# A seventeenth 1 MB weight slot, and later keys, in an eight-core transformer layer

### What is the reference?

```python
h = rmsnorm(x, attn_norm)
q, k, v, xr, yr = split(h @ w_in)                       # w_in 2048 x 5120
q, k = rmsnorm(q per 64), rmsnorm(k per 64)             # 8 heads, two halves each
o_attn = rmsnorm((softmax(q1 k1 + bias, masked) - lam * softmax(q2 k2 + bias, masked)) @ v)
h_rnn = linear_scan(gates(causal_conv(xr)))             # width 1024
o_rnn = rmsnorm(h_rnn * gelu(yr))
x = x + concat(o_attn, o_rnn) @ w_out                   # 2048 x 2048
x = x + cross_attention(rmsnorm(x), rmsnorm(mem))       # xq, xk, xv: 2048 x 512, xo: 512 x 2048
g, u = split(rmsnorm(x) @ w_gate_up)                    # 2048 x 11264
out = x + (silu(g) * u) @ w_down                        # 5632 x 2048
```

### What does the change do?

Memory below the slots is packed 3.1 KB tighter and the work area is laid out anew relative to `WORK`; that makes room for one more slot. Ten R slots are open from the start before, eleven after; R13 opens at chunk 133 and not at 121; R16 takes over what R10 was. To share memory: the mask `barred` takes the place of `valid`; the sums of squares of x stay in x_sqs; the squares of the keys (`key_sq`) lie where the recurrent branch had its buffers, so they wait for its end (`h_ready`), and the normalisation, the transposes and the scores of the first four heads move 7 chunks later. The second read of the bias on GpSimd moves behind the powers of k1 and r.

```diff
@@ -141,7 +141,7 @@
 SCAN_C = [c + HALF for c in GATE_C]
 Q_C = [LAST[f"q{i}"] + 3 for i in range(2)]
-KEY_LAG = [4, 2]
+KEY_LAG = [11, 2]
 KT_C = [LAST[f"k{i}"] + 9 + KEY_LAG[i] for i in range(2)]
 Y_C = LAST["yr1"] + 3
 QK_C = [KT_C[0] + 2, KT_C[0] + 4, Q_C[1] + 4, Q_C[1] + 6]
@@ -185,10 +185,12 @@
-PLACES = {**{f"R{n}": 64 + 8 * n for n in range(10)}, "R10": 196.875, "R11": 180.75, "R12": 188.75, "R13": 144, "R14": 204.875, "R15": 212.875,
-          "W0": 16, "W1": 24, **{f"X{n}": 32 + 8 * n for n in range(4)}}
-OPENS = {**{f"R{n}": -1 for n in (0, 1, 2, 3, 4, 5, 6, 7, 14, 15)}, "R8": LAST["xr0"] + 4, "R9": LAST["xr0"] + 4,
-         "R10": GATE_C[1] + HALF, "R11": OT_C[1] + 1, "R12": OT_C[1] + 1, "R13": KMT_C + 1,
+WORK = 140.875
+PLACES = {**{f"R{n}": 60.875 + 8 * n for n in range(10)}, "R10": WORK + 56.875, "R11": WORK + 32.75, "R12": WORK + 40.75,
+          "R13": WORK + 4, "R14": WORK + 64.875, "R15": WORK + 72.875, "R16": WORK + 48.875,
+          "W0": 12.875, "W1": 20.875, **{f"X{n}": 28.875 + 8 * n for n in range(4)}}
+OPENS = {**{f"R{n}": -1 for n in (0, 1, 2, 3, 4, 5, 6, 7, 10, 14, 15)}, "R8": LAST["xr0"] + 4, "R9": LAST["xr0"] + 4,
+         "R16": GATE_C[1] + HALF, "R11": OT_C[1] + 1, "R12": OT_C[1] + 1, "R13": XQ_C + 2,
          **{n: LAST["xv"] for n in ("W0", "W1", "X0", "X1", "X2", "X3")}}
 HALVED = [("xr0", 0), ("d1", KF // KT // 2 - 1)]
@@ -313,50 +315,52 @@
             accs = sb("accs", [P, 2, NB])
...
-            valid, barred, share = sb("valid", [P, S]), sb("barred", [P, S]), sb("share", [P, 2])
+            valid, share = sb("valid", [P, S]), sb("share", [P, 2])
+            barred = valid
...
-            sums = sb("sums", [P, KT * S])
...
-        tok, tok_sq = at(144, "tok", [P, TB, NB]), at(148, "tok_sq", [P, TB, NB])
...
-        kT, kmT = at(156, "kT", [P, 4, S]), at(156, "kmT", [P, XH, M])
...
-        q_sq, y_sum = at(168, "q_sq", [P, 4, 2 * T]), at(168, "y_sum", [P, 2, T])
...
-        x_sqs = at(188.875, "x_sqs", [P, KD, S])
-        oT = at(176.75, "oT", [P, KD, T])
-        v, lg = at(180.75, "v", [P, TB, NB]), at(184.75, "lg", [P, 2, 2, S])
...
-        os, os_sq, y_sq = at(191.75, "os", [P, 2, 2 * P]), at(193.75, "os_sq", [P, 2, P]), at(194.75, "y_sq", [P, RT, T])
...
+        def work(kb, name, shape):
+            return at(WORK + kb, name, shape)
...
+        kT, kmT = work(8, "kT", [P, 4, S]), work(8, "kmT", [P, XH, M])
...
+        q_sq, y_sum, sums = work(20, "q_sq", [P, 4, 2 * T]), work(20, "y_sum", [P, 2, T]), work(20, "sums", [P, KT * S])
...
+        tok_sq = work(22, "tok_sq", [P, TB, NB])
...
+        two_w, os_sq = work(26, "two_w", [P, 2, 2, T]), work(27, "os_sq", [P, 2, P])
...
+        x_sqs = work(40.875, "x_sqs", [P, KD, S])
+        oT, v, key_sq = work(28.75, "oT", [P, KD, T]), work(32.75, "v", [P, TB, NB]), work(32.75, "key_sq", [P, TB, NB])
+        lg, aT = work(36.75, "lg", [P, 2, 2, S]), work(40.75, "aT", [P, 2, 2, TB, T])
+        os, y_sq = work(42.75, "os", [P, 2, 2 * P]), work(42.75, "y_sq", [P, RT, T])
...
@@ -452,7 +456,7 @@
                         sp.wait_ge(x_sq, KC)
                         sp.wait_ge(x_own, 2)
                         sp.wait_ge(xres_ready, 1)
-                    if slot == "R10":
+                    if slot == "R16":
                         b, r = AUX[("gate", RT - 1)]
                         sp.wait_ge(aux_done[b], r + 1)
@@ -462,7 +466,7 @@
                         sp.wait_ge(aux_done[b], r + 1)
                     if slot == "R13":
-                        b, r = AUX[("kmt", 1)]
+                        b, r = AUX[("xs",)]
                         sp.wait_ge(aux_done[b], r + 1)
                     if slot[0] in "WX":
@@ -590,15 +594,15 @@
             mask(0)
             powers("q0")
             mask(1)
-            powers("k0")
+            powers("k0", "k1")
+            pool.wait_ge(y_squared, 1)
+            fold(y_sq, RT, y_sum, y_summed)
+            powers("r")
             b, r = AUX[("qk", 1)]
             pool.wait_ge(aux_free[b], r + 1)
             read_bias(1)
-            powers("k1")
-            pool.wait_ge(y_squared, 1)
-            fold(y_sq, RT, y_sum, y_summed)
-            powers("r", "o0", "q1")
+            powers("o0", "q1")
             for j in range(KC):
                 add_squares(j, tok_sq, 2, mem_sq, mem_added)
             powers("o1", "mem", "xk")
@@ -714,11 +718,10 @@
                     mm = pe.matmul(to[0:H, 0:ROW], rel[:, :], onehot[:, :], start=True, stop=True)
                 if kind in ("xss", "mss"):
                     pe.wait_ge(sums_ready, 1 if kind == "xss" else 2)
-                    halves = 2 if kind == "xss" else 1
+                    of = [x_sqs[:, 0, :], x_sqs[:, 1, :]] if kind == "xss" else [sums[:, 0:S]]
                     for b in range(TB):
-                        for h in range(halves):
-                            mm = pe.matmul(to[:, b:b + 1], sums[:, h * S + b * P:h * S + (b + 1) * P], over[:, 0:1],
-                                           start=h == 0, stop=h == halves - 1)
+                        for h, part in enumerate(of):
+                            mm = pe.matmul(to[:, b:b + 1], part[:, b * P:(b + 1) * P], over[:, 0:1], start=h == 0, stop=h == len(of) - 1)
                 if kind == "own":
                     pe.wait_ge(rs_ready, FACTORS["x"][2])
@@ -901,7 +904,10 @@
             def square_tok(g):
                 for b, r in BANKS[g]:
                     act.wait_ge(acc_free[b], r + 1)
-                act.activation(tok_sq[:, :, :], tok[:, :, :], ACT.Square).then_inc(tok_squared, 1)
+                if g == "k0":
+
+                    act.wait_ge(h_ready, 2)
+                act.activation((tok_sq if g == "xk" else key_sq)[:, :, :], tok[:, :, :], ACT.Square).then_inc(tok_squared, 1)
             def to_accs(g, scale):
@@ -1216,10 +1222,6 @@
                     dve.tensor_scalar(dc(C_SUB), col("da_subln"), 1.0 - LAMBDA_INIT, None, ALU.mult)
                     dve.tensor_scalar(dc(C_KG), col("da_k_norm"), col("da_q_norm"), DH ** -0.5, ALU.mult, ALU.mult)
                     dve.tensor_scalar(dc(C_XKG), col("xk_norm"), col("xq_norm"), XD ** -0.5, ALU.mult, ALU.mult)
-                if c == 9:
-
-                    dve.wait_ge(small_in, 32)
-                    dve.tensor_scalar(barred[:, :], valid[:, :], MASKED, -MASKED, ALU.mult, ALU.add).then_inc(barred_ready, 1)
                 if c == 10:
                     dve.wait_ge(spl_ready, 1)
@@ -1263,6 +1265,11 @@
                     dve.wait_ge(own_ready, 1)
                     dve.tensor_copy(ss[:, 0:1], to[:, 0:1]).then_inc(free, 1)
                 if c in BIASED_C:
+                    if c == BIASED_C[0]:
+
+                        dve.wait_ge(x_masked, 2)
+                        dve.wait_ge(small_in, 32)
+                        dve.tensor_scalar(barred[:, :], valid[:, :], MASKED, -MASKED, ALU.mult, ALU.add).then_inc(barred_ready, 1)
                     dve.wait_ge(bias_in, 32 * (BIASED_C.index(c) + 1))
                     dve.wait_ge(barred_ready, 1)
                     dve.tensor_tensor(bias[:, :, :], bias[:, :, :], barred[:, :].unsqueeze(1).broadcast_to([P, 4, S]), ALU.add)\
@@ -1272,7 +1279,7 @@
                 dve.wait_ge(tok_squared, ("k0", "k1", "xk").index(name) + 1)
                 a, k, _ = FACTORS[name]
-                dve.tensor_reduce(ss[:, a:a + k], tok_sq[:, :, :].rearrange("p b (h n) -> p (b h) n", n=n), AX, ALU.add)\
+                dve.tensor_reduce(ss[:, a:a + k], (tok_sq if name == "xk" else key_sq)[:, :, :].rearrange("p b (h n) -> p (b h) n", n=n), AX, ALU.add)\
                    .then_inc(dve_s, mine.one())
                 dve.wait_ge(dve_s, mine.n)
                 add_eps(name, 1.0 / n)
@@ -1464,8 +1471,7 @@
                     if n == 3:
                         dve.wait_ge(x_added, 3)
                     to, a, b, k = ((0, 0, 4, 4), (8, 8, 12, 4), (0, 0, 8, 4), (0, 0, 2, 2))[n]
-                    dst = x_sqs[:, to:to + k, :] if n < 3 else sums[:, :].rearrange("p (k t) -> p k t", k=2)
-                    dve.tensor_tensor(dst, x_sqs[:, a:a + k, :], x_sqs[:, b:b + k, :], ALU.add)\
+                    dve.tensor_tensor(x_sqs[:, to:to + k, :], x_sqs[:, a:a + k, :], x_sqs[:, b:b + k, :], ALU.add)\
                        .then_inc(x_added if n < 3 else sums_ready, 1)
                 if c == SS2_C + 4:
                     mean(("ss2",), "x2")
```

More of the change, by code:

```diff
@@ L319, in build @@
             diag, sm = sb("diag", [T, T]), sb("sm", [P, 2, 8])
-            sums = sb("sums", [P, KT * S])
-        w_hi = at(16, "w_hi", [P, RING, KT, NB], F32R)
-        xT = at(32, "xT", [P, KD, XW], F32R)
+        w_hi = at(12.875, "w_hi", [P, RING, KT, NB], F32R)
+        xT = at(28.875, "xT", [P, KD, XW], F32R)
         raw = {s: at(kb, f"raw_{s}", [P, 2 * KT, NB]) for s, kb in PLACES.items()}
         w_lo = {s: at(kb, f"w_lo_{s}", [P, 2 * KT, NB], F32R) for s, kb in PLACES.items()}
-        srcT = at(128, "srcT", [P, KD, S])
```

(40 more changed lines are left out.)

### What does the profiler show before the change?

How to read it: one execution, slowest core, us unless ns; L and a number is a source line. 1 busy time by engine, 2 the same in 40 slices (tenths; PEclk the granted TensorE clock), 3 DMA queues, 4 the chain that set the end, 5 groups by cost and what they waited for, 6 DMA issues and landing times.

```text
span 631.0 us, 6357 instructions; the slowest of 8 cores (622.5 to 631.0 us)
## 1 busy us (share of the span) xinstructions
PE 563.1 (89%) x2530; PEld 299.2 (47%) x2530; DVE 172.3 (27%) x267; ACT 188.1 (30%) x312; POOL 56.8 (9%) x71
## 2 busy tenths in 40 slices
PE   2999999999999999999999999999996776777675
PEld 1776666766666666565743433343431221222121
DVE  2695466485524862134111000000000000000000
ACT  3845684756417662234120100101100000000000
POOL 3030030302301320012002000000000000000000
PEclk9999999999999999999868888888899999999999
DMA  8999999998687899999899999999999999999995
GB/s 242 312 339 339 332 311 333 329 326 263 205 269 246 269 319 316 341 321 333 279 316 335 327 349 342 344 325 324 341 342 339 333 336 334 340 338 338 341 334 196
DMA packets 29093, 198.71 MB, mean 315 GB/s; under 512 B 3288, under 2 KB 4184, under 8 KB 5768
## 3 DMA queue, kind: packets, MB, share of 16 engines
q1 hardware_dynamic: 27792, 195.38, 93.2%
q0 software_dynamic: 752, 2.27, 1.5%
q10 hardware_dynamic: 520, 0.66, 0.3%
HBM read 197.38 MB, written 0.92 MB: 314 GB/s over the span
## 4 chain that ended last, share of the span: by engine, by line
PE 67%; DMA 29%; SPq 1%; ACT 1%; DVE 1%; POOL 1%; issue 1%; DVEq 0%; ACTq 0%
PE acc L678 29%; DMA raw_R<-in_w_gate_up 16%; DMA raw_R<-in_w_down 11%; PE acc L666 10%; PE acc L668 9%; PE acc L667 9%; PE aux L691 3%; DMA raw_R<-in_w_in 2%; PE acc L691 2%; PE aux L702 1%; PE aux L745 1%; PE aux L762 1%; PE aux L770 1%; SPq L495 1%; PE aux L746 1%
## 5 line engine op out<-in xcount | busy, mean ns | idle before, releaser
L678 PE MATMUL acc<-raw_R,x2T 128*64 128x512 f32 x544 | 138.9, 658 | 20.1 <-DMA raw_R<-in_w_gate_up 20.1
L666 PE MATMUL acc<-w_hi,xT 128*128 128x512 f32 x256 | 107.1, 418 | 12.6 <-DVE xT L1188 12.6
L668 PE MATMUL acc<-w_hi,xT 128*128 128x512 f32 x256 | 102.0, 398 | 0.0
L667 PE MATMUL acc<-w_lo_R,xT 128*128 128x512 f32 x256 | 101.9, 398 | 0.0
L1507 DVE TENSOR_TENSOR w_lo_R<-raw_R,w_hi 128x1024 fp32r<-128x1024 f32 x63 | 80.2, 1285 | 77.9 <-ACT w_hi L1163 77.6
L678 PEld LDWEIGHTS acc<-raw_R,x2T 128*64 128x64 f32 x544 | 39.9, 148 | 107.7 <-issue 79.7
L1163 ACT ACTIVATE w_hi<-raw_R 128x1024 fp32r<-128x1024 f32 x63 | 64.5, 1049 | 13.0 <-DMA raw_R<-in_w_in 8.2
L666 PEld LDWEIGHTS acc<-w_hi,xT 128*128 128x128 f32 x256 | 49.2, 192 | 39.4 <-issue 26.7
L1478 DVE TENSOR_TENSOR hT<-gate,acc 128x256 f32<-128x256 f32 x11 | 4.6, 422 | 221.5 <-ACT gate L1137 221.5
L1132 ACT ACTIVATE accs<-acc,rs 128x512 f32<-128x512 f32 x22 | 15.1, 688 | 144.5 <-PE acc L678 144.5
L668 PEld LDWEIGHTS acc<-w_hi,xT 128*128 128x128 f32 x256 | 49.2, 192 | 11.3
(11 more groups left out here) (193 smaller groups left out, 415.6 us busy)
## 6 DMA issues: line engine op xcount, KB each, us to landing
raw_R<-in_w_gate_up SPq DMA_DIRECT2D x64, 1024.0 KB, 32.5
raw_R<-in_w_in SPq DMA_DIRECT2D x39, 1024.0 KB, 22.9
raw_R<-in_w_out SPq DMA_DIRECT2D x16, 1024.0 KB, 7.3
raw_X<-in_w_gate_up SPq DMA_DIRECT2D x16, 1024.0 KB, 32.3
raw_R<-in_w_down SPq DMA_DIRECT2D x15, 1024.0 KB, 33.6
raw_W<-in_w_gate_up SPq DMA_DIRECT2D x8, 1024.0 KB, 31.2
raw_R<-in_xk_w SPq DMA_DIRECT2D x4, 1024.0 KB, 6.3
raw_R<-in_xv_w SPq DMA_DIRECT2D x4, 1024.0 KB, 10.8
```

The source lines that it names most:

```text
L666: pe.matmul(to, x_h, hi[:, k, :], start=first, stop=False)
L667: pe.matmul(to, x_h, lo[:, k, :], start=False, stop=False)
L668: mm = pe.matmul(to, x_l, hi[:, k, :], start=False, stop=last)
L678: mm = pe.matmul(bank(g)[k * T:(k + 1) * T, :], stationary(g, tiles[n]), raw_of(c)[:, k, :], start=i == 0, stop=n >= len(tiles) - KT)
```

### How fast was the old version?

| | before |
|---|---|
| time, median of 3 runs | 627.43 us (627.03 to 673.16) |
| time of the profiled execution | 632.87 us |
| its span, slowest core | 631.0 us (cores 622.5 to 631.0) |
| busy: PE, DVE, ACT, POOL | 563.1, 172.3, 188.1, 56.8 us |
| moved by DMA | 198.71 MB, mean 315 GB/s |
| GB/s in the 40 slices, slices 9 to 14 (126 to 221 us) | 326 263 205 269 246 269 |
| the same, slices 17 to 21 (252 to 331 us) | 321 333 279 316 335 |
| PE busy in 50 to 300 us | 50.0, 50.0, 49.9, 50.0, 48.7 of 50 us each |
| PE busy in 450 to 600 us | 41.1, 35.0, 33.0 of 50 us each |
| one chunk of an own-row group (4 matmuls), chain of waits | 1.01 us |

### Did it help?

The edit cost 1.2% of the run time.

The changed kernel took 635.36 us, median of 4 runs (633.63 to 654.54), beside 627.61 us for the kernel before (median of 4). The ratio is 1.0117, with a 95% interval of 1.0089 to 1.0146: 1.2% slower, or 5.6 to 9.2 us, where +1.5 us had been forecast. The one run of each that lies far above the rest was disturbed and is left out of the ratio.

The account below looks back on a forecast made before the run. TensorE was taken to set the pace early and the weight stream from about 316 us to the end; -3.0 us (slot) + 4.5 us (TensorE idle) = +1.5 us, so 629.0 us, range 624.3 to 633.0.

Parts of the forecast that it names:

- What bounds the kernel: TensorE without real gaps from 50 to 300 us; the weight stream near 340 GB/s from about 316 us to the end.
- The idle stretch: Before y at chunk 58, TensorE waits for the bank ScalarE empties at its chunk 61: idle some 4.5 us.
- Its price: The idle stretch delays the xv projection and everything after it: +4.5 us in the sum.
- The slot's worth: Seventeenth slot opens at the cross-attention scores; its 1.05 MB fits the stream's hole at 308 to 316 us: -3.0 us.
- The sum: Whole kernel: -3.0 + 4.5 = +1.5 us, no change by the bound; 629.0 us expected.
- The strongest way to slower: k1's transposes and two probability transposes, crowded into chunks 64 to 66, stall TensorE repeatedly: 642 us (over 2% slower: 0.03).

### Why was the prediction wrong?

The kernel became 1.2% slower (5.6 to 9.2 us) because one copy on ScalarE now waits for a step of TensorE that had been moved behind it. The change also delays the work on the keys by 7 weight chunks, which puts the transposes of the first keys, k0, at chunk 57; the copy of the second keys, k1, into the same buffer is at ScalarE's chunk 57 and must wait for them, where ScalarE otherwise runs four chunks ahead. It then needs 5 us to catch up before it frees the bank that TensorE wants next. TensorE stands idle 4.38 us and runs at 1.2 GHz for about 8 us behind that. From the gate steps of the recurrence to the first pv step (probabilities by values) of the attention it took 132.8 us where it had taken 124.3. With only the later keys put into the kernel before, it was 1.4% slower and that stretch 132.9 us; with the whole change kept and this one copy placed behind ScalarE's copies of the transposed keys (kT) the stretch was 124.5 us, and the kernel was 0.2 and 0.5% faster than before in two measurements.

Point by point:

- **What bounds the kernel**, that TensorE sets the pace up to the xv projection and the stream of weights from there to the end: held. What is lost at 150 to 165 us comes through to the end: with only the later keys the stretch was 8.6 us longer, and the spans of the cores with an undisturbed clock (a mean over 0.98) 8.1 us.
- **The idle stretch**, forecast from ScalarE's rows as some 4.5 us of TensorE waiting for kT at the y step (behind chunk 58, it turns the gate input yr of the recurrent branch into yT): held, 4.38 us, in the place and by the chain of ScalarE's operations that had been named. One word was off: the bank that kT must free is one of the two aux banks, and not an accumulator bank.
- **Its price**: this is the step that failed. The prediction said that TensorE "stands idle for some 4.5 us" and put those 4.5 us into the sum as all that the held copy costs. The term measured 8.5 us. What was left out is that TensorE's clock falls to half behind such a stretch: the y matmuls took 3.68 us and not 1.93, the next chunk 1.91 and not 1.01, the scores 2.00 and not 1.06, together 3.6 us. With TensorE kept busy by repeated matmuls during the same wait, y took 2.00 us, the stretch fell to 129.0 us on six cores, and the kernel was 0.6% slower than before where the change was 1.2%. So 3.8 of the 8.5 us are the clock's and 4.7 are the wait's, by the six cores whose clock stayed up.
- **The slot's worth**, forecast as 1.05 MB at 346 GB/s, 3.0 us: the size was right (seventeen slots against sixteen in otherwise equal kernels without the held copy: 0.56% or 3.5 us by the times, 2.9 us by the cores with an undisturbed clock). The way was wrong, so that the size came out right is in part luck: the prediction had the seventeenth slot open just before the pause of the stream at 308 to 316 us and fill it, and took that hole of 1.1 MB for the reason. But one more slot is open from the start. The megabyte is moved between 130 and 180 us (14.0 and not 12.9 MB) and kept; the pause at 308 us is as deep with seventeen as with sixteen.
- **The sum**: -3.0 + 8.5 = +5.5 us would have been 0.88%, just under the measured interval (0.89 to 1.46%). The range went up to 633.0 us, 2.4 us short of the result: it had room for a longer wait and none for what the wait does to the clock. The ratio of 1.0117 is 7.3 us at its centre, of which the two terms account for 5.5. The other 1.8 us are as much as half the width of the interval, and no run shows a cause for them.
- **The strongest way to slower**, crowding of k1's transposes and the probability steps at chunks 64 to 66: did not come about. TensorE waited 0.4 us there.

### What carries over to other kernels?

When a step is moved later in a software pipeline, look for what reuses its buffer on the engine that runs ahead: the cost is not the step's own lateness but that this engine loses its lead, and does everything that it had put off before it frees what the slow engine needs. Here a second look at the order of two copies was worth more (8.5 us) than the slot for which the memory was found (3 us). Price an idle stretch of TensorE of a few us by the gap and by what runs at half clock behind it; the second part shows as busy time, so look at the granted clock beside the waits. The extra prefetch slot, in this kernel that ends on its stream, was worth its bytes over the stream's rate, once, and the bytes were won where the stream first waited for slots.

### What did the runs show of the hardware that was not expected?

- The clock also fell to half where TensorE had no wait of 4 us. In the kernel before, on core 0, it waits 0.98 us for a copy on VectorE, does 16 matmuls, then 0.52 us pass for which no wait shows, and the next 16 matmuls take 5.35 us; on core 1 of the same run, with the same wait and the same 0.52 us, they take 3.65 us. The chain of waits of core 0 before:

```profile
308.65 0.76 DVE vm L1411
309.42 0.18 issue
309.60 1.97 PE aux L820 x16
311.57 0.52 issue
312.09 5.35 PE acc L678 x16
```

  The granted clock there was 0.57 in 312 to 316 us; cores 1, 2 and 3 kept 1.00. No cost shows at the end, which the stream sets: core 0 had the second shortest span of the eight, 624.8 us.
- Cores 4 and 5 of the profile before had a granted clock of 0.81 from some 292 us on, cores 0, 1, 6 and 7 of the kernel with the repeated matmuls too. In the profile before, from the first pv to the first xpv matmul, core 4 took 125.3 us where core 0 took 122.9. None of the runs shows what brings it on.
